# Splitting the input tile by tile, a single-pass forget product, and the first low halves ahead of the forget chain

### What does this kernel compute?

```
mod = silu(c) @ w_mod + b_mod                     # 6 segments of 1024
u = x * (1.0 + sc_a) + sh_a
proj = u @ w_in                                   # w_in: 1024 x 3592
fq, fk, fv, fgate, fforget, sq, sk, sv = split(proj)   # each 512 wide, fforget 8 wide
log_f = log_sigmoid(fforget + b_forget)
o_fox = forgetting_attention(fq, fk, fv, log_f)   # uses F = cumsum(log_f)
o_sb  = stick_breaking_attention(sq, sk, sv)
...                                               # norms, output projection, experts
```

### Which lines change?

The input is split tile by tile (128x512) where it was split in pairs, ScalarE and VectorE take the first four tiles ahead of the others, and the products of the first piece go with the tile in the outer loop and the unit in the inner one. The last input tile is transposed into a bank of its own, and so earlier. The forget weights are split too, high halves in columns 0 to 7 and low halves in columns 32 to 39 of one 40-column operand: eight products with the high tiles give high x high and low x high at once, eight more with the low tiles give high x low; VectorE adds the two parts. The low halves of units 0 to 3 are done before the modulation pieces and the forget chain of the fifth piece, where they stood in the turn after it.

```diff
@@ -160,6 +160,8 @@
         resid = tiles(RQ[:, 4096:8192], TB)
         vf, vs = (tiles(RV[:, n * 2048:(n + 1) * 2048], TB) for n in range(2))
         gateT = tiles(RG[:, :], 4)
+        w_forget_split = region(MR, "RV")[:, 0:40 * KT].rearrange("p (t m) -> p t m", t=KT)
+        f_part = RQ[0:HEADS, 4096:4096 + T]
 
 
         def head_place(h):
@@ -318,7 +320,7 @@
         S = {}
         for name in """rows_landed x_landed wf_landed bf_landed xr_landed br_landed wr_landed
             lnrow_landed lnrow0_landed consts cols_up cols_ready cond_exp cond_ready mod_summed mod_up mod_ready
-            xT_up uT_ready f_up f_abs f_exp f_ready unit_done unit_ready unit_low gate_ready
+            xT_up uT_ready wf_split f_up f_abs f_exp f_ready unit_done unit_ready unit_low gate_ready
             z_ready clamped sp_log sp_ready r_ready stick_ready
             s_ready max_ready prob_ready t_up pT_ready fox_ready sb_ready
             fox_sq sb_sq fox_freed sb_freed xr_landed_2 means_made
@@ -702,21 +704,24 @@
             act.wait_ge(S["mod_ready"], 2)
             def uT_even(t):
                 act.wait_ge(S["xT_up"], t + 1)
-                act.activation(uT[:, t, :], ps[:, t % 7, :], ACT.Identity,
+                act.activation(uT[:, t, :], ps[:, t, :], ACT.Identity,
                                scale=modc[:, SC_A * KT + t:SC_A * KT + t + 1],
                                bias=modc[:, SH_A * KT + t:SH_A * KT + t + 1]).then_inc(S["uT_ready"], 1)
 
             def uT_high(t):
 
-                act.wait_ge(S["uT_ready"], t // 2 + 1)
-                act.wait_ge(S["uT_ready_d"], t // 2 + 1)
-                act.activation(uT_split[0][:, t:t + 2, :], uT[:, t:t + 2, :], ACT.Copy).then_inc(S["uT_high"], 1)
-
-            for t in (0, 4):
-                uT_even(t)
-                uT_even(t + 2)
+                act.wait_ge((S["uT_ready"], S["uT_ready_d"])[t % 2], t // 2 + 1)
+                act.activation(uT_split[0][:, t, :], uT[:, t, :], ACT.Copy).then_inc(S["uT_high"], 1)
+
+            uT_even(0)
+            uT_high(0)
+            uT_even(2)
+            for t in range(1, 4):
                 uT_high(t)
-                uT_high(t + 2)
+            uT_even(4)
+            uT_even(6)
+            for t in range(4, KT):
+                uT_high(t)
 
             def forget_log():
 
@@ -946,7 +951,7 @@
 
             def x_tile(t):
                 for b in range(TB):
-                    ins = pe.transpose(ps[:, t % 7, b * P:(b + 1) * P], x_tok[:, b, t * P:(t + 1) * P], ident[:])
+                    ins = pe.transpose(ps[:, t, b * P:(b + 1) * P], x_tok[:, b, t * P:(t + 1) * P], ident[:])
                 ins.then_inc(S["xT_up"], 1)
 
             def mod_column(pos):
@@ -961,10 +966,10 @@
                 x_tile(t)
             mod_column(0)
             mod_column(1)
-            pe.wait_ge(S["uT_ready"], 1)
+            pe.wait_ge(S["mod_ready"], 2)
             x_tile(7)
-            pe.wait_ge(S["uT_ready"], KT // 2)
-            pe.wait_ge(S["uT_ready_d"], KT // 2)
+            pe.wait_ge(S["uT_ready"], 2)
+            pe.wait_ge(S["uT_ready_d"], 2)
 
             def product(out, lhs, rhs, first, last):
 
@@ -999,15 +1004,16 @@
                     mod_column(MOD_BEFORE[m])
                 pe.wait_ge(S["front_freed"], FRONT_AT["win", m] + 1)
                 w = [tiles(split_piece(m % SPLIT_SLOTS, n), 4) for n in range(2)]
-                pe.wait_ge(S["uT_split_done"], 2 * part + 2 if m < 2 else 4)
-                for r in range(4):
-                    u = 4 * g + r
-                    if g and part == 0:
-                        pe.wait_ge(S["unit_ready"], u - 3)
-                        if g <= GATE:
-                            pe.wait_ge(S["unit_low"], u - 3)
-                    for k in range(4):
+                for r, k in ([(r, k) for k in range(4) for r in range(4)] if m == 0 else
+                             [(r, k) for r in range(4) for k in range(4)]):
+                        u = 4 * g + r
                         t = 4 * part + k
+                        if m < 2:
+                            pe.wait_ge(S["uT_split_done"], t + 1)
+                        if g and part == 0 and k == 0:
+                            pe.wait_ge(S["unit_ready"], u - 3)
+                            if g <= GATE:
+                                pe.wait_ge(S["unit_low"], u - 3)
                         tok = [uT_split[n][:, t, r * P:(r + 1) * P] for n in range(2)]
                         if g in (FV, SV):
                             lhs, rhs = tok, [w[n][:, k, :] for n in range(2)]
@@ -1015,16 +1021,19 @@
                             lhs = [w[n][:, k, r * P:(r + 1) * P] for n in range(2)]
                             rhs = [uT_split[n][:, t, :] for n in range(2)]
                         ins = product(ps[:, r, :], lhs, rhs, t == 0, t == KT - 1)
-                    if part == 1:
-                        ins.then_inc(S["unit_done"], 1)
+                        if part == 1 and k == 3:
+                            ins.then_inc(S["unit_done"], 1)
                 if part == 0:
                     ins.then_inc(S["first_half_used"], 1)
                 if m == 1:
-                    pe.wait_ge(S["wf_landed"], 16)
+                    pe.wait_ge(S["wf_split"], 1)
                     pe.wait_ge(S["mod_ready"], 2)
                     for t in range(KT):
-                        ins = pe.matmul(ps[0:HEADS, 7, :], w_forget[:, t, :], uT[:, t, :], start=(t == 0),
-                                        stop=(t == KT - 1))
+                        pe.matmul(ps[0:40, 7, :], w_forget_split[:, t, :], uT_split[0][:, t, :], start=(t == 0),
+                                  stop=(t == KT - 1), skip_group_check=True)
+                    for t in range(KT):
+                        ins = pe.matmul(ps[0:HEADS, 7, :], w_forget_split[:, t, 0:HEADS], uT_split[1][:, t, :],
+                                        start=False, stop=(t == KT - 1), skip_group_check=True)
                     ins.then_inc(S["f_up"], 1)
 
             def fox_scores(h, b):
@@ -1352,10 +1361,9 @@
                 dve.tensor_tensor(split_piece(m % SPLIT_SLOTS, 1), raw_piece(n % RAW_SLOTS),
                                   as_f32(split_piece(m % SPLIT_SLOTS, 0)), ALU.subtract).then_inc(S["front_freed"], 1)
 
-            def uT_low(pair):
-                dve.wait_ge(S["uT_high"], pair + 1)
-                ts = slice(2 * pair, 2 * pair + 2)
-                dve.tensor_tensor(uT_split[1][:, ts, :], uT[:, ts, :], as_f32(uT_split[0][:, ts, :]), ALU.subtract
+            def uT_low(t):
+                dve.wait_ge(S["uT_high"], t + 1)
+                dve.tensor_tensor(uT_split[1][:, t, :], uT[:, t, :], as_f32(uT_split[0][:, t, :]), ALU.subtract
                                   ).then_inc(S["uT_split_done"], 1)
 
             def mod_column(pos):
@@ -1374,24 +1382,34 @@
             dve.wait_ge(S["mod_ready"], 2)
             def uT_odd(t):
                 dve.wait_ge(S["xT_up"], t + 1)
-                dve.tensor_scalar(uT[:, t, :], ps[:, t % 7, :], modc[:, SC_A * KT + t:SC_A * KT + t + 1],
+                dve.tensor_scalar(uT[:, t, :], ps[:, t, :], modc[:, SC_A * KT + t:SC_A * KT + t + 1],
                                   modc[:, SH_A * KT + t:SH_A * KT + t + 1], ALU.mult, ALU.add
                                   ).then_inc(S["uT_ready_d"], 1)
 
-            for t in (1, 3, 5):
-                uT_odd(t)
+            uT_odd(1)
+            uT_odd(3)
             uT_low(0)
-            uT_low(1)
+            for t in range(1, 4):
+                uT_low(t)
+            uT_odd(5)
             uT_odd(7)
-            uT_low(2)
-            uT_low(3)
+            for t in range(4, KT):
+                uT_low(t)
+
+            dve.wait_ge(S["wf_landed"], 16)
+            step(dve.memset(as_f32(w_forget_split), 0.0))
+            step(dve.tensor_copy(w_forget_split[:, :, 0:HEADS], w_forget[:]))
+            dve.tensor_tensor(w_forget_split[:, :, 32:40], w_forget[:], as_f32(w_forget_split[:, :, 0:HEADS]),
+                              ALU.subtract).then_inc(S["wf_split"], 1)
 
             def forget_rows():
 
                 dve.wait_ge(S["f_up"], 1)
-                dve.wait_ge(S["uT_split_done"], KT // 2)
+                dve.wait_ge(S["uT_split_done"], KT)
                 dve.wait_ge(S["bf_landed"], 16)
-                step(dve.tensor_scalar(fgt[0], ps[0:HEADS, 7, :], bf_col[:, 0:1], None, ALU.add))
+                step(dve.tensor_copy(f_part, ps[32:32 + HEADS, 7, :]))
+                step(dve.scalar_tensor_tensor(out=fgt[0], in0=ps[0:HEADS, 7, :], scalar=bf_col[:, 0:1], in1=f_part,
+                                              op0=ALU.add, op1=ALU.add))
                 dve.scalar_tensor_tensor(out=fgt[1], in0=fgt[0], scalar=-1.0, in1=fgt[0], op0=ALU.mult, op1=ALU.max
                                          ).then_inc(S["f_abs"], 1)
                 step(dve.tensor_scalar(fgt[0], fgt[0], 0.0, None, ALU.min))
@@ -1423,7 +1441,10 @@
```

(5 more changed lines are left out.)

### What did one profiled run look like?

One profiled execution on the slowest core, in us unless ns is written; L12 is line 12 of the kernel. 1 busy time (PEld: TensorE's weight loads), 2 busy tenths in 40 slices (PEclk: granted clock), 3 DMA queues, 4 the chain that ended last, 5 costly groups with the idle time before them and its releaser, 6 DMA issues.

```text
span 1080.8 us, 12966 instructions
## 1 busy us (share of the span) xinstructions
PE 975.9 (90%) x4520; PEld 788.1 (73%) x4520; DVE 839.5 (78%) x742; ACT 576.7 (53%) x480; POOL 141.2 (13%) x168
## 2 busy tenths in 40 slices
PE   2577999999888994789999999999999999999975
PEld 2446888876666784578888888888888888888742
DVE  5677742547877356789989989999999999999866
ACT  0430222045655123367777777777777777777700
POOL 2301120022112342100000000000000000000012
PEclk9697999999989995799999999999999999999988
DMA  9887963364453514779999999999999999999615
GB/s 348 334 331 253 357 217 89 107 224 127 111 154 109 187 59 156 281 294 395 386 393 386 399 386 394 381 379 402 382 392 392 389 401 393 393 381 412 255 68 205
DMA packets 91260, 316.20 MB, mean 293 GB/s; under 512 B 7392, under 2 KB 7488, under 8 KB 91232
## 3 DMA queue, kind: packets, MB, share of 16 engines
q1 hardware_dynamic: 80144, 280.54, 69.4%
q0 software_dynamic: 7392, 25.80, 6.7%
q10 hardware_dynamic: 3696, 9.48, 2.2%
HBM read 290.08 MB, written 25.72 MB: 292 GB/s over the span
## 4 chain that ended last, share of the span: by engine, by line
PE 80%; DVE 9%; issue 3%; DMA 3%; ACT 3%; SPq 1%; POOL 0%; DVEq 0%; POOLq 0%; ACTq 0%
PE ps L972 70%; PE ps L1250 3%; DMA RAW_f<-in_w_mod_dram 2%; PE ps L986 1%; PE ps L1198 1%; PE ps L956 1%; DVE RAW_f L1465 1%; DVE RG_f L1342 1%; PE ps L1054 1%; DVE RE_f32r L1469 1%; PE ps L1026 1%; DVE RE_f32r L1470 1%; PE ps L1076 1%; ACT RAW_f L780 1%; DMA RAW_f<-expert_rows,dest 0%
## 5 line engine op out<-in xcount | busy, mean ns | idle before, releaser
L972 PE MATMUL ps<-SPLIT_f32r,RE_f32r 128*128 128x512 f32 x2576 | 614.5, 393 | 8.2 <-DVE RE_f32r L1734 8.2
L972 PEld LDWEIGHTS ps<-SPLIT_f32r,RE_f32r 128*128 128x128 f32 x2576 | 485.0, 189 | 109.1 <-issue 6.2
L1715 DVE TENSOR_TENSOR SPLIT_f32r<-RAW_f,SPLIT_f32r 128x2048 fp32r<-128x2048 f32 x204 | 464.3, 2290 | 51.2 <-ACT SPLIT_f32r L870 47.9
L870 ACT ACTIVATE SPLIT_f32r<-RAW_f 128x2048 fp32r<-128x2048 f32 x204 | 391.4, 1920 | 158.1 <-PE ps L972 158.1
L972 PE MATMUL ps<-RA_f32r,SPLIT_f32r 128*128 128x512 f32 x320 | 104.1, 405 | 15.9 <-DVE RQ_f32r L1417 12.2
L972 PEld LDWEIGHTS ps<-RA_f32r,SPLIT_f32r 128*128 128x128 f32 x320 | 62.7, 196 | 30.6 <-DVE SPLIT_f32r L1352 13.1
L697 ACT ACTIVATE SPLIT_f32r<-RAW_f 128x2048 fp32r<-128x2048 f32 x14 | 26.6, 1908 | 86.2 <-PE ps L972 47.6
L638 POOL COPY row_now<-row_idx 128x1 int32 (+1 forms) x17 | 7.9, 466 | 481.6 <-PE ps L1250 481.6
L972 PE MATMUL ps<-RE_f32r,SPLIT_f32r 128*128 128x512 f32 x160 | 64.4, 402 | 0.0
L1342 DVE SCALAR_TENSOR_TENSOR RG_f<-RAW_f,cond,RG_f 128x1024 f32<-128x1024 f32 x42 | 53.9, 1283 | 4.7 <-DMA RAW_f<-in_w_mod_dram 2.4
L1352 DVE TENSOR_TENSOR SPLIT_f32r<-RAW_f,SPLIT_f32r 128x2048 fp32r<-128x2048 f32 x12 | 27.5, 2290 | 27.5 <-ACT SPLIT_f32r L697 26.8
(11 more groups left out here) (244 smaller groups left out, 884.5 us busy)
## 6 DMA issues: line engine op xcount, KB each, us to landing
RAW_f<-in_w_gate_dram SPq DMA_DIRECT2D x68, 1024.0 KB, 7.2
RAW_f<-in_w_up_dram SPq DMA_DIRECT2D x68, 1024.0 KB, 7.5
RAW_f<-in_w_down_dram SPq DMA_DIRECT2D x68, 1024.0 KB, 7.1
RAW_f<-in_w_mod_dram SPq DMA_DIRECT2D x24, 1024.0 KB, 9.7
RAW_f<-in_w_in_dram SPq DMA_DIRECT2D x14, 1024.0 KB, 8.2
RQ_f32r<-qk_rows SPq DMA_DIRECT2D x40, 256.0 KB, 4.2
expert_rows<-RA_f ACTq DMA_DIRECT2D x18, 512.0 KB, 6.8
qk_rows<-RQ_f32r POOLq DMA_DIRECT2D x32, 256.0 KB, 6.0
```

The costliest lines, as they stand in the source:

```text
L870: act.activation(split_piece(n0 % SPLIT_SLOTS, 0), raw_piece(n0 % RAW_SLOTS), ACT.Copy).then_inc(S["split_h"], 1)
L972: ins = pe.matmul(out, lhs[a], rhs[b], start=first and n == 0, stop=last and n == 2)
L1715: dve.tensor_tensor(split_piece(n0 % SPLIT_SLOTS, 1), raw_piece(n0 % RAW_SLOTS), as_f32(split_piece(n0 % SPLIT_SLOTS, 0)), ALU.subtract).t ...
```

### How fast was the old version?

| | before |
|---|---|
| median of 3 runs | 1080.0 us (1077.34 to 1080.46) |
| the profiled execution | 1082.57 us, span 1080.8 us |
| PE busy (matmul) | 975.9 us, 90% |
| DVE busy | 839.5 us, 78% |
| ACT busy | 576.7 us, 53% |
| TensorE clock granted, mean | 0.952 |

### What happened to the run time?

Faster: a run takes 0.73% less time than it did.

The changed kernel takes 1073.26 us (median of 7 runs, 1071.34 to 1074.91); the kernel before, over 7 runs, 1081.3 us (1077.34 to 1083.43). The ratio is 0.9927, with a 95% interval of 0.9915 to 0.994: 7.9 us faster, between 6.5 and 9.2. The profiled execution took 1074.91 us, its span is 1073.2 us (1080.8 before).

The account below looks back on a forecast made before the run. The prediction took VectorE's fixed order up to unit 4's low half as the bound: 7.0 us net off that list, 6.6 us sooner at the fifth piece's end and lasting, so 1073.5 us, range 1068 to 1078.

Parts of the forecast that it names:

- some 21 us, won by the end of the fourth weight piece, would shrink to about 7 at the fifth: TensorE's input products: fourth piece ends near 92 us, but unit 4's low half on VectorE comes only 7.0 us sooner, at 103.0.
- the 103.0: VectorE's low half of unit 4: predicted at 103.0 us for 110.02 before, 7.0 us net sooner, done at 103.9.
- 6.6 us would last to the end: Fifth piece ends near 118.0 us for 124.6; VectorE again has 6 us of slack per group, so 6.6 us should last.
- the late low halves and a lowered clock together stretch a piece after the gap: Third piece before, taken over for the fifth after: both together make 13.96 us of 10.97, 3.0 us more.
- the first product comes 3.3 us sooner: Start of TensorE's input products: about 3.3 us sooner, though later work still holds the first four units to about 69 us.
- the forget product costs 3.6 us, 3.4 less: TensorE after the first two pieces: sixteen single-pass products at 0.227 us cost 3.6 us for 6.98 before, 3.4 less.
- single-tile splits might delay GpSimd's low half and all behind it by 3 us: Strongest way to no gain: ScalarE's splits delay landings 3 us or more, the new gap costs more; about 1079.5 us.

### Why was the prediction right, and where its steps were off?

**The main cause.** The gain comes from the order of VectorE's work, not from TensorE's shortened work. Moving the low halves of the first four units ahead of the forget chain, alone and with nothing else of the change, took the kernel from 1082.2 to 1072.0 us; all the rest of the change without that move took it only to 1080.0 us. Before, TensorE waited 12.2 us ahead of the third weight piece while VectorE ran the forget chain; VectorE in turn had waited 4.1 us for the forget product and 6.3 us for TensorE's next column products. With the new order VectorE has neither wait ahead of the low half that TensorE needs next. The rest of the change is no help: counted from the last column products ahead of the first input product, the same work in every kernel, the fifth piece ends after 90.8 us before, after 83.5 us with the whole change and after 80.9 us with the new order alone.

**That some 21 us, won by the end of the fourth weight piece, would shrink to about 7 at the fifth: right.** The prediction said that the third piece starts near 69 us for 87 and the fourth ends near 92, that the fifth would still wait for the low half of unit 4 in VectorE's fixed order, and that this comes at 103.0 and is done at 103.9 us. Measured: 69.41 us, 93.3 us (20 us sooner than before), and 103.13 to 103.8 us. The fifth piece was put at 104.0 and started at 103.96; its end was put at 118.0 and was 117.63, for 124.64 before. Two small misses cancel in the 103.0: VectorE began the pair of modulation pieces at 70.98 us and not at 71.3, and took 32.15 us from there to the low half where the terms give 31.7. Cutting 3.2 us out of the forget chain moved the fifth piece's start 3.45 us sooner, so VectorE's list does set it.

**That 6.6 us would last to the end: right, a little small.** 7.0 us are there at the fifth piece in the two traces (7.3 counted from the column products), VectorE waits 6.0 us for TensorE in the next group as the prediction had it, and the kernel is 7.9 us faster (6.5 to 9.2). That the predicted 1073.5 us lies so close to the measured 1073.26 is luck: the gain was 1.4 us larger than forecast, and the kernel before measured 1081.3 us beside the changed one, 1.3 us more than the 1080.0 that the forecast started from.

**That the late low halves and a lowered clock together stretch a piece after the gap: the first half fell.** It is the clock alone. The windows of the kernel before, in the middle of its third piece (busy us of PE, PEld, DVE, ACT and POOL, then the granted clock), and the low halves of units 1 to 3 in its VectorE timeline:

```profile
91.00:93.00 2.00, 2.00 (x6) 1.56 (x5) 1.77 (x2) 0.00 (x0) 0.76 (x2) 0.50 1.03 384
93.00:95.00 2.00, 2.00 (x10) 1.62 (x10) 1.95 (x3) 0.00 (x0) 0.96 (x2) 0.98 0.95 268
```

```profile
89.60 0.69 DVE L1417 SCALAR_TENSOR_TENSOR RQ_f32r<-ps,RQ_f32r 128x512 fp32r<-128x512 f32 x1 [0.15 <-DVE RG_f L1342]
...
93.06 1.29 DVE L1417 SCALAR_TENSOR_TENSOR RQ_f32r<-ps,RQ_f32r 128x512 fp32r<-128x512 f32 x2 [0.25 <-DVE RG_f L1342]
```

The clock is 0.50 until 93 us and then full. At half clock the matmuls follow each other every 0.427 us, so a unit's 12 take 5.1 us, and the first unit, from 87.08, ends at 92.2 us, long after the low half of unit 1 (90.3); the second ends at about 95.3, after that of unit 2 (93.7). No low half was waited for. Fourteen products at 0.427 instead of 0.227 us make 2.8 of the 3.0 us. The same term, taken over as 3.0 us for the fifth piece of the changed kernel, measured 2.7.

**That the first product comes 3.3 us sooner: mis-sized.** It came 2.65 us sooner, counted from the column products in both traces, and it bought nothing: as the prediction said, later work still held the first four units to about 69 us. With the input split in pairs again, the kernel took 1073.7 us, not to be told from the whole change, and the fifth piece began at the same place and ended 0.7 us sooner. TensorE had idled 8.1 us ahead of it instead of 10.7, and its clock was full again 4 us into the piece instead of 5; the link between the two is not shown, since 15.9 us of idling, in the kernel without the new order, cost less after them (2.7 us) than 12.2 us before (3.0).

**That the forget product costs 3.6 us, 3.4 less: right, but no gain from it arrives.** It took 3.7 us for 7.0. But the 3.3 us lie in front of a gap of TensorE, while the extra copy that joins the two halves (0.7 us) lies on VectorE's list, ahead of what ends the gap. With the new order and the single-pass product the kernel took 1073.7 us, with the new order alone 1072.0, and its fifth piece ended 1.9 us later; 0.7 of it is the copy, 0.3 the clock, and 0.9 a later landing of the fifth weight piece. The prediction has no term for this last one. Counted from the column products, ScalarE could begin on that piece after 31.1 and 31.2 us in the two kernels without the single-pass product and after 31.8 to 32.0 in the four with it, so it goes with the product; by what way stays open.

**That single-tile splits might delay GpSimd's low half and all behind it by 3 us: it did not happen.** GpSimd's second low half began 12.84 us after the column products in the whole change and 12.42 us with the input split in pairs, so 0.4 us later and not 3, and the transfer of the fifth weight piece was issued 0.4 us later as well (24.80 for 24.36). It landed at the same place in both (31.97 and 31.95), and the pair of modulation pieces started at the same place too (36.83 and 36.80).

### What carries over to other kernels?

Where an engine with a fixed order of work feeds the busiest one, look in its list for the item that the busy engine waits for and for what stands ahead of it; a chain that nobody needs soon, as a forget gate that only the attention stage reads, belongs behind such items, and moving four operations ahead of it was worth more than halving the busy engine's own product. Then follow the same list to the next item that is waited for: the time won at the first gap shrinks to what the list itself has lost, here from 20 us to 7. Time taken off the busy engine just ahead of its gap only makes the gap longer: without the new order TensorE's shortened front turned 12.2 us of waiting into 15.9. A gap also costs more than its length, here 1.8 to 3.0 us at the lower clock behind each.

### What did the runs show of the hardware that was not expected?

A subtraction of 128x64 elements took 4.59 us on VectorE. VectorE's timeline of the changed kernel, and GpSimd's:

```profile
46.51 0.33 DVE L1400 MEMSET RV_f32r<- 128x320 f32 x1
46.87 0.20 DVE L1401 CAST RV_f32r<-w_forget 128x64 fp32r<-128x64 f32 x1
47.10 4.59 DVE L1402 TENSOR_TENSOR RV_f32r<-w_forget,RV_f32r 128x64 fp32r<-128x64 f32 x1
```

```profile
46.99 4.62 POOL L533 TENSOR_TENSOR SPLIT_f32r<-RAW_f,SPLIT_f32r 128x2048 fp32r<-128x2048 f32 x1 [6.70 <-ACT SPLIT_f32r L699]
```

The memset and the cast ahead of it took 0.33 and 0.20 us. The subtraction, with two inputs in SBUF, began 0.1 us after GpSimd's own subtraction from SBUF and ended with it. With the input split in pairs the same subtraction began 0.08 us after GpSimd's and took 4.60 us. The Trainium skill ("SBUF — State Buffer", section "Who interferes with whom") says that a VectorE instruction with two SBUF inputs contends with a GpSimd instruction that reads SBUF, and that the port pair they share is an exclusive lock; the trace agrees with its 4.59 us. It cost nothing here, since VectorE's next work waited for the same subtraction on GpSimd.

The length of a stretch at half clock after a gap was not fixed, and the length of the gap does not tell it. The 48 products (one weight piece) that follow TensorE's gap took 12.72 us after a gap of 3.9 us, 12.77 after 7.3, 12.99 after 8.1, 13.67 after 10.7, 13.96 after 12.2 and 13.67 after 15.9, for 10.96 undisturbed: from 1.8 to 3.0 us on top of each gap, with little difference between 3.9 and 7.3 us and less after 15.9 than after 12.2.
